# A hybrid gMLP and conv encoder layer: conv transposes by chunk, statistics in one run, tiles, conv weights and weight loads moved

**Profile.** The page is one execution under the profiler, slowest core; times in us unless marked ns, Lnnn a source line. Parts: engine busy times, 40 slices in busy tenths (PEclk is TensorE's granted clock), DMA queues, the critical chain, the costliest instruction groups (busy, mean ns, idle before and its releaser), DMA issues.

```text
span 728.5 us, 11003 instructions; the slowest of 8 cores (721.6 to 728.5 us)
## 1 busy us (share of the span) xinstructions
PE 689.7 (95%) x3694; PEld 319.2 (44%) x3694; DVE 313.0 (43%) x372; ACT 181.5 (25%) x296; POOL 91.1 (12%) x214
## 2 busy tenths in 40 slices
PE   3989899899989899999999999999999999999994
PEld 1444444444444454444444444444444444444441
DVE  3665256255435245533333333333343434335657
ACT  4333453363343243001010111010101010113233
POOL 3122223222202021010100000100010000001112
PEclk9999999999989999999999999999999999999998
DMA  8979985073059815285242000530006300001224
GB/s 195 172 215 197 185 156 156 18 149 73 24 111 145 134 39 93 52 147 106 40 85 50 1 0 1 106 68 1 1 1 116 58 1 1 1 0 80 96 112 177
DMA packets 50998, 61.26 MB, mean 84 GB/s; under 512 B 31969, under 2 KB 42337, under 8 KB 49794
## 3 DMA queue, kind: packets, MB, share of 16 engines
q1 hardware_dynamic: 46482, 36.97, 20.9%
q0 software_dynamic: 4464, 23.59, 18.7%
HBM read 66.29 MB, written 10.52 MB: 105 GB/s over the span
## 4 chain that ended last, share of the span: by engine, by line
PE 81%; DMA 9%; DVE 3%; issue 2%; ACT 2%; POOL 1%; SPq 1%; DVEq 0%; POOLq 0%; ACTq 0%
PE psall L557 41%; PE psall L570 20%; PE psall L448 5%; PE psall L542 4%; PE psall L506 4%; DMA arena<-h_scratch 3%; DMA arena<-x 3%; PE psall L472 3%; PE psall L493 2%; DMA arena<-w_in 2%; DMA arena<-arena 1%; PE psall L517 1%; PE psall L528 1%; DVE arena L844 1%; ACT arena L676 1%
## 5 line engine op out<-in xcount | busy, mean ns | idle before, releaser
L557 PE MATMUL psall<-arena 128*128 128x512 bf16 x1408 | 316.9, 379 | 0.4 <-issue 0.4
L557 PEld LDWEIGHTS psall<-arena 128*128 128x128 bf16 x1408 | 137.6, 98 | 166.4 <-issue 1.1
L570 PE MATMUL psall<-arena 128*128 128x512 bf16 x704 | 164.8, 379 | 1.2 <-DVE arena L921 1.2
L915 DVE TENSOR_TENSOR arena<-arena,psall 128x512 bf16<-128x512 f32 x88 | 60.5, 687 | 188.1 <-PE psall L557 180.2
L921 DVE TENSOR_TENSOR arena<-arena,psall 128x1024 f32<-128x1024 f32 x80 | 97.6, 1221 | 87.9 <-PE psall L570 87.8
L753 ACT ACTIVATE arena<-psall 128x512 f32<-128x512 f32 x88 | 52.2, 594 | 326.2 <-PE psall L557 326.2
L570 PEld LDWEIGHTS psall<-arena 128*128 128x128 bf16 x704 | 68.7, 98 | 85.0 <-issue 2.6
L676 ACT ACTIVATE arena<-arena 128x1024 bf16<-128x1024 f32 (+1 forms) x49 | 51.7, 1056 | 99.5 <-DVE arena L921 47.1
L326 POOL TENSOR_SCALAR arena<-arena 128x1 f32<-128x1 f32 (+1 forms) x81 | 23.0, 283 | 314.0 <-ACT arena L676 230.1
L448 PE MATMUL psall<-arena 128*128 128x512 bf16 x256 | 59.6, 389 | 1.4 <-ACT arena L707 1.3
L542 PE MATMUL psall<-arena 128*128 128x512 bf16 x256 | 56.1, 379 | 1.4 <-DVE arena L907 1.4
(11 more groups left out here) (57 smaller groups left out, 285.0 us busy)
## 6 DMA issues: line engine op xcount, KB each, us to landing
arena<-h_scratch SPq DMA_DIRECT2D x32, 270.0 KB, 6.5
arena<-x SPq DMA_DIRECT2D x16, 512.0 KB, 11.0
y<-arena SPq DMA_DIRECT2D x16, 512.0 KB, 2.6
arena<-w_gate POOLq DMA_DIRECT2D x8, 512.0 KB, 7.8
arena<-w_up POOLq DMA_DIRECT2D x8, 512.0 KB, 11.2
arena<-w_in POOLq DMA_DIRECT2D x3, 1024.0 KB, 18.2
arena<-w_down POOLq DMA_DIRECT2D x3, 1024.0 KB, 7.5
arena<-w_down POOLq DMA_DIRECT2D x2, 1280.0 KB, 17.8
```

Of the source, the lines that this page charges most:

```text
L557: ins = pe.matmul(bank(bk), lhsT=wt[:, 1024 * c + 128 * dc:1024 * c + 128 * dc + 128], rhs=hnT[g][:, dc, :], start=(dc == 0), stop=(dc == 7))
L570: ins = pe.matmul(bank(bk + hf), lhsT=actT[ui % 2][:, c, 128 * j:128 * j + 128], rhs=wdb[p % 2][:, 1024 * c + 512 * hf:1024 * c + 512 * hf ...
L915: dve.tensor_tensor(out=actT[ui % 2][:, c, :], in0=sl[m % 2], in1=bank(PU_BANKS[m % 2]), op=ALU.mult).then_inc(s["v_act"], 1)
```

**Timings so far.**

| what | value |
|---|---|
| time, median of three runs | 729.28 us |
| the profiled execution's own time | 730.11 us |
| its span (slowest core; all 721.6 to 728.5) | 728.5 us |
| TensorE matmul busy | 689.7 us, 95% |
| VectorE, ScalarE, GpSimd busy | 313.0, 181.5, 91.1 us |
| chain that ended last: TensorE, DMA | 81%, 9% |
| FFN matmuls (L557 and L570) busy | 316.9 and 164.8 us |
| TensorE's first matmul of the projections | at 16.78 us |
| first FFN matmul | at 232.94 us |

**Computes.**

```python
def gmlp_spatial_gating(z, ln_g, ln_b, w_s, b_s):
    u, v = jnp.split(jax.nn.gelu(z), 2, axis=-1)
    v = layer_norm(v, ln_g, ln_b)
    ...   # 128-position blocks, 4 heads, lower block mask on w_s
    sg = jnp.einsum('hij,bnjhc->bnihc', w, vb) + b_s.T[None, None, :, :, None]
    return u * sg.reshape(bsz, s, A_WIDTH)

def conformer_conv_module(z, conv_w, conv_b, ln_g, ln_b):
    a, g = jnp.split(z, 2, axis=-1)
    h = a * jax.nn.sigmoid(g)
    h = causal_depthwise_conv(h, conv_w) + conv_b      # width 31
    return jax.nn.silu(layer_norm(h, ln_g, ln_b))

def reference(...):                      # D 1024, W_in 1024 x 2048, FFN hidden 2816
    z = rms_norm(x, norm1_g) @ w_in
    y_a = gmlp_spatial_gating(z[..., :1024], ...)
    y_b = conformer_conv_module(z[..., 1024:], ...)
    h = x + jnp.concatenate([y_a, y_b], axis=-1) @ w_out
    h = h + swiglu(rms_norm(h, norm2_g), w_gate, w_up, w_down)
    return rms_norm(h, final_norm_g)
```

**Modification.**

- `stage_E1` transposes the conv's first three channel chunks for all four tiles as soon as these three are evacuated, then the fourth chunk.
- The conv statistics of the four tiles stand together on VectorE, and the GLU that stood among them comes after; on ScalarE the second tanh moves one place ahead.
- In groups 1 and 2 the next group's later two tiles are scaled after the third and fourth residual, not after the first and second; in group 0 tiles 6 and 7 are scaled later, after the bias and after the second gate.
- The conv weights `cw` are built on VectorE after group 0's gates, not at the start.
- The later part of portion 0's gate and up weights is loaded only when the last conv's history has landed.
- W_out's sum takes the conv half first and waits for the gated chunks one by one.
- At the start, the row of the first norm is loaded ahead of x, tiles 0 and 1 take it from PSUM, and ScalarE does one small Square before x is there.

```diff
+            sp.dma_start(out=g1row[0:1, :], in_=rows_d[0:1, 0:D]).then_inc(s["d_g1"], 16)
             load_x_first(0)
-            sp.dma_start(out=g1row[0:1, :], in_=rows_d[0:1, 0:D]).then_inc(s["d_g1"], 16)
...
                     lo, hi = 1024 * lo, 1024 * hi
+                    if p == 0 and lo:
+                        gp.wait_ge(s["d_hs1"], 64 * NG)
                     gp.dma_start(out=wgb[b][:, lo:hi], in_=wg_d[:, f0 + lo:f0 + hi]).then_inc(s[done], 16)
...
-            def stage_E1(g, j):
-                b = E1_BANKS[j]
-                wait_bank(b)
-                pe.wait_ge(s["a_cT"], 4 * g + 4)
-                for k in range(4):
-                    ins = pe.transpose(out=bank(b)[:, 128 * k:128 * k + 128], in_=cT[g % 2][:, k, 128 * j:128 * j + 128],
-                                       identity=identf)
-                ins.then_inc(s["p_E1"], 1)
-                held[b] = (s["a_cn"], 4 * g + j + 1)
+            def stage_E1(g):
+
+                for ks in (range(3), range(3, 4)):
+                    pe.wait_ge(s["a_cT"], 4 * g + ks[-1] + 1)
+                    for j in range(4):
+                        b = E1_BANKS[j]
+                        if ks[0] == 0:
+                            wait_bank(b)
+                        for k in ks:
+                            ins = pe.transpose(out=bank(b)[:, 128 * k:128 * k + 128],
+                                               in_=cT[g % 2][:, k, 128 * j:128 * j + 128], identity=identf)
+                        if ks[-1] == 3:
+                            ins.then_inc(s["p_E1"], 1)
+                            held[b] = (s["a_cn"], 4 * g + j + 1)
...
-                pe.wait_ge(s["v_ya"], 4 * g + 4)
                 pe.wait_ge(s["a_si"], 4 * g + 4)
                 for hf in range(2):
-                    for ec in range(8):
+                    for ec in (4, 5, 6, 7, 0, 1, 2, 3):
+                        if ec < 4:
+                            pe.wait_ge(s["v_ya"], 4 * g + ec + 1)
...
+            act.wait_ge(s["v_ones"], 1)
+            act.activation(out=junk[:, 0:128], in_=ones, func=AF.Square, scale=1.0 / 32.0).then_inc(s["a_warm"], 1)
...
                     c_normal(4 * g)
+                    tanh(glu_of(i, 1), ZB_BANKS[1][0])
                     c_normal(4 * g + 1)
-                    tanh(glu_of(i, 1), ZB_BANKS[1][0])
...
-                scale_xs(n, xres[:, t, :], r1[:, n:n + 1])
+                scale_xs(n, xres[:, t, :], r1[:, n:n + 1], row=bank(4, 1024) if t < 2 else grow)
...
+            xs_tile(0)
+            xs_tile(1)
             dve.tensor_copy(out=grow[:], in_=bank(4, 1024)).then_inc(s["v_grow"], 1)
             dve.wait_ge(s["v_grow"], 1)
-            for t in range(4):
-                xs_tile(t)
+            xs_tile(2)
+            xs_tile(3)
...
-                    xs_tile(6)
                     dve.wait_ge(s["v_wst"], 2)
...
                     ins.then_inc(s["v_bias"], 1)
+                    xs_tile(6)
...
                     for j in range(4):
                         c_stats(4 * g + j)
-                        if j == 2:
-                            glu(glu_of(i, 1), ZB_BANKS[1][1])
+                    glu(glu_of(i, 1), ZB_BANKS[1][1])
...
-                    if i == 0 and h == 0:
+                    if i == 0 and h == 1:
                         xs_tile(7)
...
-                if i >= 1:
+                if i == 0:
+
+                    id_b = cpk[:, C_ID32:C_ID32 + 32].unsqueeze(1).broadcast_to([128, 16 * QUADS, 32])
+                    cw_b = cpk[:, C_CWQ:C_CWQ + 16 * QUADS].unsqueeze(2).broadcast_to([128, 16 * QUADS, 32])
+                    dve.scalar_tensor_tensor(out=cw[:], in0=cw_b, scalar=0.5, in1=id_b, op0=ALU.mult, op1=ALU.mult).then_inc(
+                        s["v_cw"], 1)
+                else:
                     for j in range(4):
                         residual(4 * g + j)
-                        if j < 2 and i + 1 < NG:
-                            xs_tile(4 * (i + 1) + 2 + j)
-                        elif j < 2:
+                        if j >= 2 and i + 1 < NG:
+                            xs_tile(4 * (i + 1) + j)
+                        elif j < 2 and i + 1 == NG:
                             hn_tile(4 + j)
```

More of the change, by code:

```diff
@@ L39 @@
     "d_T0", "d_T1", "d_y0", "d_y1", "d_y2", "d_y3",
-    "a_sq1", "a_T", "a_gv", "a_gu", "a_th", "a_thh", "a_cT", "a_cn", "a_si", "a_sq2", "a_sl", "a_sq3",
+    "a_warm", "a_sq1", "a_T", "a_gv", "a_gu", "a_th", "a_thh", "a_cT", "a_cn", "a_si", "a_sq2", "a_sl", "a_sq3",
     "v_small", "v_grow", "v_cw", "v_wst", "v_ones", "v_bias", "v_xs", "v_glu", "v_gluh", "v_vst", "v_vn", "v_tmp", "v_ya", "v_cst",
@@ L536, in stage_F @@
                 pe.wait_ge(s["d_wout"], 16)
-                pe.wait_ge(s["v_ya"], 4 * g + 4)
                 pe.wait_ge(s["a_si"], 4 * g + 4)
                 for hf in range(2):
-                    for ec in range(8):
+                    for ec in (4, 5, 6, 7, 0, 1, 2, 3):
+                        if ec < 4:
+                            pe.wait_ge(s["v_ya"], 4 * g + ec + 1)
                         side = yaT[g % 2][:, ec, :] if ec < 4 else yTb[:, ec - 4, :]
                         ins = pe.matmul(bank(b + hf), lhsT=side[:, 128 * j:128 * j + 128],
-                                        rhs=wout[:, ec, 512 * hf:512 * hf + 512], start=(ec == 0), stop=(ec == 7))
+                                        rhs=wout[:, ec, 512 * hf:512 * hf + 512], start=(ec == 4), stop=(ec == 3))
                 ins.then_inc(s["p_F"], 1)
@@ L628, in tensor_program @@
                         conv(g, k)
-                    for j in range(4):
-                        stage_E1(g, j)
+                    stage_E1(g)
                     z_b(i, 1)
@@ L753, in silu @@
                 act.activation(out=sl[m % 2], in_=bank(PG_BANKS[m % 2]), func=AF.Silu).then_inc(s["a_sl"], 1)
+            act.wait_ge(s["v_ones"], 1)
+            act.activation(out=junk[:, 0:128], in_=ones, func=AF.Square, scale=1.0 / 32.0).then_inc(s["a_warm"], 1)
+            last_square.append((s["a_warm"], 1))
             x_square(0)
@@ L837, in after_small, with scale_xs @@
                 dve.wait_ge(s["v_small"], small[0])
-            def scale_xs(n, src, rr, npart=128):
+            def scale_xs(n, src, rr, npart=128, row=grow):
                 if n - 2 > HALO_N:
@@ L843, in scale_xs @@
                     dve.wait_ge(s["p_T"], n - 1)
-                dve.scalar_tensor_tensor(out=xs[n % 2][0:npart, :], in0=src, scalar=rr, in1=grow[0:npart, :], op0=ALU.mult,
+                dve.scalar_tensor_tensor(out=xs[n % 2][0:npart, :], in0=src, scalar=rr, in1=row[0:npart, :], op0=ALU.mult,
                                          op1=ALU.mult).then_inc(s["v_xs"], 1)
```

**After the run.** The edit hardly moved the run time (-0.39%).

The changed kernel takes 728.0 us (median of 8 runs) against 730.91 us for the kernel before on the same chip: ratio 0.9961, 95% interval 0.9947 to 0.9976, so 2.9 us faster. The forecast was 719.5 us. A few runs of each kernel in which one die ran at a lower clock are left out of all ratios.

A forecast was written before the change was run, and what follows sets the result against it. TensorE, 95% busy, was taken as the bound, with the change acting on its waits in the first 270 us. Gains of 14.2 us less the losses counted against them gave about 10 us: 719.5 us, range 714 to 725.

The forecast's parts named there:

- The direction: Whole kernel: faster, chance 0.92; same 0.05, slower 0.03.
- the hold on the weights: Last conv, before portion 0: holding back three fifths of the weights removes the 2.1 us wait for history.
- the transposes by chunk: First conv transposes: they wait 2.8 us for the last conv evacuation; nine of sixteen can go ahead, gaining 2.5 us.
- the run of the four conv statistics: Second conv transposes: 5.3 us wait over three groups; statistics in one run end about 2 us earlier, gaining 4.3 us.
- the weights may come a microsecond late: Portion 0: the held-back weights may land a microsecond late, counted against the gain.
- The 1.7 us of half clock at the last conv: Conv half after its wait takes 5.32 us against 3.64 before it; without the wait, 1.7 us back.
- the 1.4 us that W_out waited for a residual: W_out: its 1.4 us wait for a residual behind the next group's tile goes.
- The half clock at the last GLU projection: Last GLU projection takes 5.86 us where 3.61 is usual; without the waits, 2.2 us back.
- the later tiles' transposes come too late: Fourth projection of groups 2 and 3: later residual tiles reach their transposing DMA about 0.7 us late, costing 1.4 us.
- the history store stands behind full DMA engines in group 1: Group 1's GLU at 90.76 us, 3.5 us after its tanh: store behind full DMA queue, about 2 us of gain lost.
- The changes at the start: Start: w_in and x set the pace, so earlier first tiles and moved conv weights bring only some 0.5 us.

**Why the prediction was right and wrong.**

The direction was right. The size, some 10 us, was not: the change brought 2.9 us (ratio 0.9961). Two parts that were booked as gains, the hold on the weights and the transposes by chunk, are losses, and two smaller terms were read from the slowest core and stood on hardly any other.

**The main cause of the gain is the run of the four conv statistics.** It takes a GLU, which waits for a tanh, out of the middle of a chain of VectorE, GpSimd and ScalarE that TensorE's second transposes wait for. From the last conv evacuation to the last normalisation the chain fell from 10.31 to 8.41 us in group 1, 1.9 us where the forecast said about 2. Put on the kernel before alone, with the tanh that goes with it, this took the wait of the second transposes from 5.3 to 0.4 us and made the kernel 0.67% faster (ratio 0.9933, 0.991 to 0.9956), at least as much as the whole change. The forecast had 4.3 us for it, and 0.67% of 730 is 4.9: mechanism and size were right.

**The main cause of the shortfall is the hold on the later part of portion 0's weights,** which are asked for only when the last conv's history has landed. The forecast counted 2.1 us of the last conv's wait and 1.7 us of its half clock as won and said that the weights may come a microsecond late. That step failed in the size of its cost. The conv's wait did go. But the weights are asked for when the history has landed, 231.02 us on the slowest core, and the DMA engines are full until 245 us; the third gate-and-up projection of portion 0 waits 1.3 to 4.4 us on five of eight cores, and on the four with the longest waits part of it runs at half clock, 5.08 us for 15 matmuls where an undisturbed core takes 3.63 for 16. With the hold alone undone the kernel took 724.22 us, ratio 0.9916: the hold costs 0.45%, about 3.3 us, where 3.8 were booked as won. Before the change weights, history and the transposed tiles shared the full DMA engines; the forecast priced the one that was to be freed and not the one that was sent to the back. The wait that went was 0.7 to 2.5 us on seven cores, the one that came 1.3 to 4.4 us on five, and the three cores that wait longest are the three slowest. The Trainium skill, DMA: Bandwidth & Descriptors, section "Issuing engines are not separate DMA queues", says that transfers started by SyncE and GpSimd run on the same 16 engines and interleave there; the trace agrees, with a DMA share of 1.00 or more in each 5 us from 220 to 245 us on the slowest core, before the change, when SyncE's history came late, and after it, when GpSimd's weights did.

**The first transposes by chunk were booked at 2.5 us and are worth nothing.** (The forecast let nine of sixteen go ahead; the kernel sends twelve.) The 2.8 us that TensorE stood before the first transposes was real time, but not time on the path: what ends last is the chain behind the fourth evacuation, and that chain starts no earlier by chunks. Alone on the kernel before they made it 0.35% slower (ratio 1.0035). The forecast added two waits that lie in one chain, one at its front and one at its end, as if each could be won by itself. In portion 0, where nothing waits for the evacuation, the first tile's transposes now end behind the other tiles' first chunks: the first statistic comes 1.69 us after the first transpose (249.84 to 251.53 us) instead of 0.88, and the second transposes and the wait up to the next gate take 3.10 us (258.50 to 261.60) instead of 2.33, with half clock behind them on three cores, 2.62 us for 7 matmuls on the slowest. What the chunks cost inside the changed kernel was not measured alone.

**Two terms stood on one or two cores.** The 1.7 us of half clock at the last conv, and the 1.4 us that W_out waited for a residual, were read from the slowest core. Before the change the conv ran at half clock on that core alone, although four others waited 1.6 to 2.5 us too, and W_out waited on two cores, 1.4 and 0.7 us. The next slowest core was 1.7 us faster, so these 3.1 us could not come off the time in full.

**The half clock at the last GLU projection** was to give back 2.2 us. It went on six of eight cores (granted clock 1.00 from 196 to 210 us) and stayed on two (0.88), one of them the slowest, where 13 of the 16 matmuls took 4.39 us. With the statistics run without the chunks it went on all eight. The Trainium skill, TensorE: Matmul & The Clock Gate, section "HAM oscillation", tells of a kernel that waits for DMA between bursts of matmuls and runs at half clock at each return; this case's traces agree in part, with 5.08 us for 15 matmuls behind the weights' wait of 2.54, but the conv half behind a wait of 2.52 on another core before ran at full clock, 3.64 us.

**Right were** that the W_out wait goes (it is gone on all cores), that the later tiles' transposes come too late (0.8 us measured, 1.4 forecast) and that the history store stands behind full DMA engines in group 1 (share 1.11 from 72 to 80 us and 1.00 to 85 us). There the GLU is released at 91.26 us by the store's landing, as early as before within 0.5 us, and TensorE, which comes earlier, waits 1.91 us for it (0.6 to 1.9 us on seven cores): part of what was won ends there, as forecast (2 us). The changes at the start, moved first tiles and conv weights among them, brought TensorE 1.6 us earlier to group 1 (57.9 to 56.3 us, mean of eight cores) where 0.5 was forecast, but the conv of group 0 then waits 1.6 us for its history on the slowest core. Which of these changes won it was not isolated.

**Open.** The conv part alone (transposes by chunk, the run of statistics, the moved tanh) gives 3.3 us (0.45%), the rest alone costs 3.7 us (0.5%), and together they give 2.9: some 3 us more than the sum, where each ratio is known to about 0.2%. Most of it is the slowest core's doing: in the mean of the eight cores the conv part gives 4.6 us and the rest costs 0.8, which makes 3.9, 1 us from the 2.9 that this mean fell by. The trace shows one way in which the parts meet: with the statistics alone W_out waits up to 3.1 us for a residual behind another tile, and the change's order of residuals removes that. How much this gives was not isolated. A kernel with neither hold nor chunks was not run, so whether the hold and the chunks are the whole shortfall stays open: with the hold undone 6.1 us of the 10 are there.

**What to carry to other kernels.**

Two waits of one engine that lie at the front and at the end of the same chain are one wait: find what ends the chain last and price only that; work pulled ahead of the front came back here as a longer wait at the end (8.1 us of waits became 8.7). To put one transfer ahead of another where the DMA engines are full, price the one that goes back by when it is needed on the slowest core, not only the one that goes ahead. Before a wait of the slowest core is booked, look for it on the other cores: what only the slowest core has is worth no more than its distance to the next. Two short waits can be better than one long one, since the clock fell on more cores behind the long one.

**What the hardware showed that was not expected.**

The same idle time cost more in one piece. In the chain of group 1's conv TensorE waited 0.95 and 1.39 us before, and with the transposes by chunk 2.37 us at once: the stretch from 142 to 152 us fell to half clock on eight cores instead of four. With the statistics in one run only the 0.94 was left, and it fell on none. Yet the length of a wait alone did not decide it: a conv wait of 2.12 us was followed by half clock (5.32 us for 64 matmuls), one of 2.52 us on another core of the same execution was not (3.64 us). And the eight cores of one program, with the same instructions, differ by 4.4 us in one wait for the same weights: what full DMA engines deliver late differs from core to core, and in the changed kernel the cores that waited longest were the slowest.
